# Twelve single blocks asked for four ahead at the end, wider loads at the start, and a shorter output chain

## What was changed

The last 12 blocks, not 4, are single transfers, and each of these waits until at most four blocks are asked for and not used. The activations come in four loads of twice the size. The bias table is laid out on the host with its zeros and comes in one load; nothing is cleared on the chip. At the end the first half's part of the channel sum is multiplied in the middle of the second half, ScalarE does its warming square root before it waits for the second half, and the second half of the output is stored from ScalarE's queue.

```diff
--- before.py
+++ after.py
@@ -98,7 +98,8 @@
 
 
 ROW = 4
-SINGLE = 4
+SINGLE = 12
+AHEAD = 4
 
 
 def transfers():
@@ -216,13 +217,12 @@
 
         raw_full = [sem(f"raw_full{s}") for s in range(RING)]
         chunks_used = sem("chunks_used")
-        x_loaded = [sem(f"x_loaded{g}") for g in range(8)]
+        x_loaded = [sem(f"x_loaded{g}") for g in range(4)]
         cols_in_s = sem("columns_loaded")
         late_in = sem("late_columns_loaded")
         tables_in = sem("bucket_tables_loaded")
         mats_in_s = sem("matrices_loaded")
         gf_in_s = sem("final_gain_loaded")
-        relb_clear = sem("bias_table_cleared")
         h_turned0 = sem("residual_turned")
         h_in = sem("residual_copied")
         gf_mm = sem("final_gain_spread")
@@ -295,21 +295,20 @@
         @block.sync
         def _(sp):
 
-            for g in range(8):
-                sp.dma_start(xT[:, 4 * g:4 * g + 4, :], xt[:, 4 * g:4 * g + 4, :]).then_inc(x_loaded[g], 16)
+            for g in range(4):
+                sp.dma_start(xT[:, 8 * g:8 * g + 8, :], xt[:, 8 * g:8 * g + 8, :]).then_inc(x_loaded[g], 16)
             for c, n in transfers():
-                if c + n > RING:
-                    sp.wait_ge(chunks_used, c + n - RING)
+                ahead = RING if c < CHUNKS - SINGLE else AHEAD
+                if c + n > ahead:
+                    sp.wait_ge(chunks_used, c + n - ahead)
                 sp.dma_start(raw[:, c % RING:c % RING + n, :].rearrange("p n w -> p (n w)"),
                              wstream[:, c:c + n, :].rearrange("p n w -> p (n w)")).then_inc(raw_full[c % RING], 16)
-            for m in range(2):
-                sp.wait_ge(out_ready[m], 1)
-                sp.dma_start(out[:, m, :], gf[:, m, :]).then_inc(out_done, 16)
+            sp.wait_ge(out_ready[0], 1)
+            sp.dma_start(out[:, 0, :], gf[:, 0, :]).then_inc(out_done, 16)
             sp.wait_ge(out_done, 32)
 
         @block.gpsimd
         def _(pool):
-            nc.gpsimd.memset(relb[:, :, :], 0.0).then_inc(relb_clear, 1)
             nc.gpsimd.memset(ones[:, :], 1.0).then_inc(ones_set, 1)
 
         @block.tensor
@@ -365,7 +364,7 @@
 
 
                 def task():
-                    pe.wait_ge(tables_in, 16 * (1 + BGROUP))
+                    pe.wait_ge(tables_in, 32)
                     if t >= 3:
                         pe.wait_ge(bias_out, t - 2)
                     for k in range(BIAS_KEYS * t, min(BIAS_KEYS * t + BIAS_KEYS, KEYS), BGROUP):
@@ -546,10 +545,14 @@
             pe.wait_ge(h1q_ready, 1)
             unit("out1", 0, 0, yc, free=(u_ready, 4), onto=h1q[:, 0, :], ready={0: (yc_ready, 1), 16: (yc_ready, 2)}, hooks={
                 4: [turn(7, sgc[:, 1, :], c_turned, (gate_c, 2))]})
-            unit("out1", 1, 1, yc, free=(sig_done, 4), onto=h1q[:, 1, :])
+
+            def first_sums():
+                pe.wait_ge(h2_squared, 1)
+                pe.wait_ge(gf_ready, 1)
+                nc.tensor.matmul(ps[:, 4, 0:1], mat("same_out"), ss2[:, 0:1], start=True, stop=False)
+
+            unit("out1", 1, 1, yc, free=(sig_done, 4), onto=h1q[:, 1, :], hooks={4: [first_sums]})
             pe.wait_ge(h2_squared, 2)
-            pe.wait_ge(gf_ready, 1)
-            nc.tensor.matmul(ps[:, 4, 0:1], mat("same_out"), ss2[:, 0:1], start=True, stop=False)
             nc.tensor.matmul(ps[:, 4, 0:1], mat("same_out"), ss2[:, 1:2], start=False, stop=True).then_inc(rms2_mm, 1)
 
         @block.vector
@@ -808,14 +811,11 @@
                 nc.scalar.activation(r[:, 2, :], r[:, 0, :], ACT.Sqrt).then_inc(root_ready, 1)
 
             act.dma_start(oh[:, :], oh_in).then_inc(tables_in, 16)
-            act.wait_ge(relb_clear, 1)
-            for j in range(BGROUP):
-                act.dma_start(relb[BUCKETS * j:BUCKETS * j + BUCKETS, :, PAIRS * j:PAIRS * j + PAIRS], relb_in)\
-                    .then_inc(tables_in, 16)
+            act.dma_start(relb[:, :, :], relb_in).then_inc(tables_in, 16)
             act.dma_start(mats[:, :, :], mats_in).then_inc(mats_in_s, 16)
             act.dma_start(cols[:, 0:EARLY], cols_in[:, 0:EARLY]).then_inc(cols_in_s, 16)
             for g in range(8):
-                act.wait_ge(x_loaded[g], 16)
+                act.wait_ge(x_loaded[g // 2], 16)
                 if g >= 2:
                     act.wait_ge(sq_added, g - 1)
                 nc.scalar.activation(sq[:, g % 2, :, :], xT[:, 4 * g:4 * g + 4, :], ACT.Square).then_inc(sq_ready, 1)
@@ -913,15 +913,17 @@
             act.wait_ge(gf_mm, 1)
             copy(gf[:, :, :], ps[:, 4:6, :], gf_ready)
             for m in range(2):
+                if m:
+                    act.wait_ge(h2_squared, m)
+                    nc.scalar.activation(warm[:, :], ones[:, 0:1], ACT.Sqrt)
                 act.wait_ge(chunks_used, end("out1", m))
-                if m:
-                    nc.scalar.activation(warm[:, :], ones[:, 0:1], ACT.Sqrt)
-                    act.wait_ge(h2_squared, m)
                 nc.scalar.activation(sqh, ps[:, m, :], ACT.Square, accum_out=ss2[:, m:m + 1]).then_inc(h2_squared, 1)
             root(4, root3)
             act.wait_ge(h2_gained, 2)
             act.wait_ge(rstd2_ready, 1)
             nc.scalar.activation(gf[:, 1, :], gf[:, 1, :], ACT.Copy, scale=root3[:, 2, :]).then_inc(out_ready[1], 1)
+            act.wait_ge(out_ready[1], 1)
+            act.dma_start(out[:, 1, :], gf[:, 1, :]).then_inc(out_done, 16)
 
 
 def buckets(rel):
@@ -982,7 +984,10 @@
 
     heads = np.arange(HEADS).reshape(2, 2, 4, 2).transpose(1, 0, 3, 2).reshape(2, PAIRS)
     sink = np.repeat(a["attn_sinks"][0][heads], OWN, 0)
-    relb = a["rel_bias"][:, heads.reshape(-1)].reshape(BUCKETS, 2, PAIRS)
+    relb = np.zeros((BGROUP, BUCKETS, 2, BGROUP, PAIRS), np.float32)
+    for j in range(BGROUP):
+        relb[j, :, :, j, :] = a["rel_bias"][:, heads.reshape(-1)].reshape(BUCKETS, 2, PAIRS)
+    relb = relb.reshape(P, 2, BGROUP * PAIRS)
     dww = a["dw_w"][0].reshape(TAPS, KB, P).transpose(2, 1, 0).reshape(P, KB * TAPS)
     gf = a["final_norm_g"].reshape(2, 4, STRIP).transpose(1, 0, 2).reshape(4, D // 4)
     gf = np.concatenate([(np.arange(4)[:, None] == np.arange(P)[None] // OUT).astype(np.float32), gf], 1)
```

## The computation

```python
h = concat([meta, x])
# layer 0: windowed attention and pooling, each gated
z = rms_norm(h, norm_g[0]) @ w_in_ab
q, k, v, gate_a, u_b, gate_b = split(z)
y_a = window_attention(q, k, v, rel_bias, sinks) * silu(gate_a)
y_b = multiscale_pool(u_b, w_pool, pool_scale) * silu(gate_b)
h = h + concat([y_a, y_b]) @ w_out_ab
# layer 1: gated causal convolution
z = rms_norm(h, norm_g[1]) @ w_in_c
val, glu_gate, gate_c = split(z)
h = h + (conformer_conv(val, glu_gate) * silu(gate_c)) @ w_out_c
return rms_norm(h, final_norm_g)[meta:]
```

## Where the time went without the edit

| what | value |
|---|---|
| time, median of 3 runs | 1438.68 us (1437.24 to 1439.08) |
| the profiled execution: its own time | 1437.78 us |
| its span on the slowest core (7) | 1436.0 us |
| spans of the 8 cores | 1428.6 to 1436.0 us |
| TensorE busy (matmuls) | 1016.1 us, 71% |
| VectorE, ScalarE busy | 191.1 us, 60.5 us |
| DMA, mean over the span | 340 GB/s, 488.25 MB |
| DMA rate in the 40th slice (35.9 us) of the span | 229 GB/s, the six slices before 342 to 348 |
| chain that ended last | DMA 69%, TensorE 30% |

### One profiled run, no edit

The page is one execution under the profiler, slowest core; times in us unless marked ns, Lnnn a source line. Parts: engine busy times, 40 slices in busy tenths (PEclk is TensorE's granted clock), DMA queues, the critical chain, the costliest instruction groups (busy, mean ns, idle before and its releaser), DMA issues.

```text
span 1436.0 us, 9842 instructions; the slowest of 8 cores (1428.6 to 1436.0 us)
## 1 busy us (share of the span) xinstructions
PE 1016.1 (71%) x4600; PEld 367.8 (26%) x4600; DVE 191.1 (13%) x250; ACT 60.5 (4%) x113; POOL 0.5 (0%) x6
## 2 busy tenths in 40 slices
PE   4889999987767776766777776666757754544554
PEld 3445455332222222222222222222214310111111
DVE  6340000621000000001005004022050100000000
ACT  3000000221000000000000000000000000000000
POOL 0000000000000000000000000000000000000000
PEclk9778888799988889889888888987776677766766
DMA  9999999999999999999999999999999999999996
GB/s 297 337 339 343 343 341 344 341 343 339 348 345 343 347 346 348 342 345 344 345 347 346 343 345 345 347 341 344 350 337 340 350 345 342 345 348 346 342 348 229
DMA packets 19376, 488.25 MB, mean 340 GB/s; under 512 B 2436, under 2 KB 2564, under 8 KB 4232
## 3 DMA queue, kind: packets, MB, share of 16 engines
q1 hardware_dynamic: 18432, 486.29, 98.2%
q10 hardware_dynamic: 904, 1.34, 0.3%
HBM read 487.10 MB, written 0.52 MB: 340 GB/s over the span
## 4 chain that ended last, share of the span: by engine, by line
DMA 69%; PE 30%; SPq 1%; ACT 0%; issue 0%; DVE 0%; ACTq 0%
DMA raw<-w_stream 69%; PE ps L345 24%; PE ps L447 2%; PE ps L449 1%; PE ps L450 1%; PE ps L466 1%; SPq L299 0%; SPq L303 0%; PE ps L387 0%; PE ps L400 0%; ACT logits L856 0%; PE ps L413 0%; PE ps L429 0%; ACT L856 0%; PE ps L414 0%
## 5 line engine op out<-in xcount | busy, mean ns | idle before, releaser
L345 PE MATMUL ps<-raw,own 128*64 128x512 f32 (+1 forms) x2304 | 580.5, 744 | 225.7 <-DMA raw<-w_stream 223.3
L345 PEld LDWEIGHTS ps<-raw,own 128*64 128x64 f32 (+1 forms) x2304 | 169.0, 158 | 606.6 <-issue 401.3
L345 PE MATMUL ps<-raw,work 128*64 128x512 f32 x800 | 210.8, 685 | 73.1 <-DMA raw<-w_stream 73.1
L345 PE MATMUL ps<-raw,q 128*32 128x512 f32 x512 | 93.0, 891 | 93.5 <-DMA raw<-w_stream 93.5
L345 PEld LDWEIGHTS ps<-raw,work 128*64 128x64 f32 x800 | 65.6, 156 | 210.1 <-issue 152.2
L345 PEld LDWEIGHTS ps<-raw,q 128*32 128x32 f32 x512 | 20.8, 155 | 164.0 <-DMA raw<-w_stream 97.8
L742 DVE SCALAR_TENSOR_TENSOR work<-ps,root,work 128x512 f32<-128x512 f32 x4 | 3.0, 750 | 284.4 <-ACT work L898 284.4
L753 DVE TENSOR_TENSOR work<-work,cols 128x3968 f32<-128x3968 f32 x8 | 34.3, 4292 | 43.3 <-ACT work L804 43.1
L447 PE MATMUL ps<-work,raw 128*128 128x208 f32 x128 | 34.4, 400 | 4.0 <-DMA raw<-w_stream 4.0
L755 DVE TENSOR_REDUCE work<-work 128x128 f32<-128x3968 f32 x8 | 34.3, 4286 | 0.3
L447 PEld LDWEIGHTS ps<-work,raw 128*128 128x128 f32 x128 | 27.5, 226 | 15.3 <-issue 10.1
(11 more groups left out here) (115 smaller groups left out, 276.8 us busy)
## 6 DMA issues: line engine op xcount, KB each, us to landing
raw<-w_stream SPq DMA_DIRECT2D x114, 4096.0 KB, 27.9
raw<-w_stream SPq DMA_DIRECT2D x4, 1024.0 KB, 27.2
work<-x_t SPq DMA_DIRECT2D x8, 416.0 KB, 11.9
cols<-cols_in ACTq DMA_DIRECT2D x1, 568.0 KB, 19.5
out_t<-bias SPq DMA_DIRECT2D x2, 256.0 KB, 2.2
mats<-mats_in ACTq DMA_DIRECT2D x1, 256.0 KB, 11.9
cols<-cols_in ACTq DMA_DIRECT2D x1, 256.0 KB, 13.1
oh<-one_hot ACTq DMA_DIRECT2D x1, 198.5 KB, 6.2
```

The source lines that it names most:

```text
L345: mm = nc.tensor.matmul(ps[rows * s:rows * s + rows, bank, :], stationary(kb, s), w, start=kb == 0 and onto is None, stop=kb == k_blocks - 1)
```

## Expected

The prediction took the weight stream to bound the kernel, TensorE waiting for every transfer in the last stage. Its terms, 4.2 - 0.5 - 0.6 - 0.3 = plus 2.8 us, gave 1441.5 us, between 1437.5 and 1445.0.

## Measured

Change in run time: +0.52%.

The kernel became slower by about half a percent: 1443.62 us, median of 6 runs (1443.18 to 1448.21), beside 1437.96 us for the kernel before (6 runs, 1436.63 to 1439.08). The ratio is 1.0052, 95% interval 1.0043 to 1.0062; it is formed from undisturbed runs, as all of these were, and is not the plain quotient of the medians (1.0039).

A forecast was written before the change was run, and what follows sets the result against it.

The forecast's parts named there:

- four blocks ahead nearly hold the pace: Last twelve blocks, after the gap: four blocks ahead, some 12 us, are enough to keep the stream's pace.
- the price of the gap: Last stage, block 444 to 459: the emptied queue makes it 39.4 us in place of 35.2, plus 4.2 us.
- the first block's products: Before block 448 is asked for: the queue stays empty for these products, 5.76/4 = 1.4 us.
- The start of a transfer: At block 448, into the empty queue: 2.2 us to land 256 KB, less 0.75 us of moving, so 1.5 us.
- The twelve blocks themselves: Blocks 448 to 459: 35.5 us at 354 GB/s, and about 1 us more for the slowest DMA engine.
- The drained transfer: Blocks 444 to 447: may land about 0.5 us sooner, as engines that finish leave bandwidth to the last.
- The chain to the output: At the end: one small product less (about 0.45 us) and some 0.15 us of ScalarE and store order, minus 0.6 us.
- The start: First 10 us of the kernel: wider packets may mend part of a poor rate, up to 1 us; 0.3 us taken off.
- The way to the other side: At the end: engines kept together, last block some 3 us sooner, about 1434.5 us; faster by over 0.2% had chance 0.11.

## Review

### Why the prediction was right in direction and too small

**The main cause** is that the stream's queue runs empty once. The rule lets block 448, the first of the last twelve, be asked for when block 444 is used, but 444 to 447 are one transfer with one semaphore, so by then all four have landed and nothing is on its way. A kernel that has only this one gap, and no limit behind it, took 1.0041 (1.0026 to 1.0056) of the time before and 53.2 us from TensorE's start on block 440 to its start on block 459 (mean of the 8 cores), where the whole change takes 53.5 and the kernel before 47.1. Of the 6.5 us between the last two, 4.8 are idle time of the DMA engines: 9.5 us in place of 4.7. The same limit of four, reached without the gap by making 444 to 447 single transfers, took 1.0001 (0.9990 to 1.0012), and the limit with its gap, put into the kernel before without the rest of the change, 1.0047 (1.0031 to 1.0064). Taking the limit away altogether gave 1.0002 (0.9993 to 1.0011).

**What the prediction had right:** that the queue empties there, why, and that four blocks ahead nearly hold the pace once the stream runs. The limit alone, without the gap, cost about 1 us of stream and nothing measurable in time.

**The step that failed is the price of the gap.** The time from block 444 to block 459 was put at 39.4 us in place of 35.2; the mean of the 8 cores was 42.7, in place of 34.95. Of the missing 3.3 us:

- The request for block 448 came later: 2.0 us after TensorE's start on 444, on every core, not the 1.4 us of the first block's products (0.6 us). The 1.4 us were the average over four blocks, and the first of them ran at a granted clock of 0.50 (1391.06 to 1392.80 us on core 0); in the kernel before, the request behind block 444 came as late (1392.03 to 1394.02 us on core 7).
- The start of a transfer was put at 1.5 us, and that held in the mean but on no single core: from the start of SyncE's request to the first packet four cores took 0.9 us and the other four 1.8 to 2.4, in the mean 1.5. The Trainium skill ("DMA: Bandwidth & Descriptors", Latency and other measured facts) gives about 0.6 us to the first byte on the queues of SyncE and ScalarE; counted from the end of SyncE's instruction, which lasts 0.33 us, the first four cores agree (0.6 us), and the others took 1.5 to 2.0.
- The twelve blocks themselves were put at the stream's pace, 35.5 us, and 1 us for the slowest DMA engine; from the first packet to the last block they took 39.2 (2.7 us, most of the miss). The prediction had the stream at full pace at once; in the first 20 us after the gap it moved 328, 308, 298 and 326 GB/s, and only then 343 (means of the cores over 5 us each). By these rates the slow stretch costs some 1.6 us, an estimate; and at 343 GB/s twelve blocks take 36.7 us, where the single stretch at 354 gave 35.5. A kernel in which block 448 alone has the wait shows the same (341, 304, 316, 331, then 340), so the look-ahead of four is not needed for it. An empty queue is not needed either: with the limit of four reached without a gap, every core had 5 us of 270 to 320 GB/s at a DMA share of 0.96 or more, after the share had dipped. Why the packets are slower after such a dip was not found out.

The 35.2 us that the price started from were not the stream's pace for twelve blocks, as the prediction read them; that they fit was a coincidence. In the kernel before, 2.2 of the 12.58 MB had already been moved when TensorE started on 444, and the DMA engines then stood idle for 4.7 us at the end (means of the cores). Draining the queue gives up that head start.

**The drained transfer landed earlier**, as foreseen, by 1.3 us rather than 0.5 (10.8 us from 440 to 444 in place of 12.1). That is a small return for the capacity that is lost meanwhile: on core 0 the share falls to 0.63, 0.34 and 0.19 in the six microseconds before the gap, and the engines idle 4.3 us from 440 to 444 (mean of the cores).

**The chain to the output was put at 0.6 us less, and brought nothing.** It did become shorter, by 0.5 us at equal clock (8.2 us from the last block to the end, against 8.7 with the old chain behind the same blocks). But with blocks 3.2 us apart and 1.9 us of work on each, TensorE's granted clock stayed at 0.50, that is 1.2 GHz, from 1405 us on (core 0), and the last block's products took 1.93 to 1.94 us on seven of eight cores. In the kernel before the last blocks come in a burst, and they took 1.06 to 1.93 us, 1.4 in the mean. The two cancel: 8.01 us before, 8.10 after, mean of the cores. It does not take the gap: with twelve single blocks and no limit the products of the last one took 1.85 us in the mean, and the way to the end 8.28.

**The start was put at 0.3 us less, and brought nothing.** The first 10 us moved 200 GB/s in place of 178 on the slowest cores, but that compares two cores: on core 0 alone the changed kernel and the three runs that share its start moved 200 to 225 GB/s, the kernel before 217, and the kernel before with the limit put in, which starts as it does, 186. Block 12 starts at 70.3 us in both kernels, mean of 8 cores.

Term by term: the sum said 4.2 - 0.5 - 0.6 - 0.3 = 2.8 us; measured were 7.8 - 1.3 + 0.1 + 0 = 6.6 us in the traces. The price of the gap is the term that was too small. (The time was put at 1441.5 us and came to 1443.62; between the medians lie 5.7 us.)

**The way to the other side** that the prediction named, engines kept together and a tidier end, is real: the end leaves about 1.3 us of the stream unused, where the kernel before leaves 4.7 (shares of 0.49 and 0.02 over its last stretches). But the time saved at the end is spent where the look-ahead shrinks, also without the gap (with the limit reached without a gap, shares of 0.74 and 0.64 there, and a time of 1.0001).

### What to carry to other kernels

When a look-ahead is cut, compare it with the transfer that is on its way at that moment: if the new depth is no larger than that transfer, and it has one semaphore, the queue must run empty (only the case of four and four was run). An emptied queue costs more than the wait that shows: the engines that finish early idle before it (here shares of 0.63, 0.34, 0.19), nothing moves in it (3.3 to 4.7 us), and the stream is slow behind it (about 315 GB/s over 20 us, in place of 343). A chain made 0.5 us shorter behind the last product is worth something only if that product keeps its clock.

### What the runs showed of the hardware

- After a restart from an empty queue the stream moved 328, 308, 298 and 326 GB/s in successive stretches of 5 us, then 343 (changed kernel, means of the 8 cores), at a share near 1; a dip of the share to 0.64 was followed by 287 GB/s at 1.00. Busy DMA engines are thus no proof of full rate. In steady stretches it moved 341 to 347 GB/s; the Trainium skill ("DMA: Bandwidth & Descriptors", Specifications) puts the limit of a core's memory reads at about 358 GB/s, and these stretches stay under it.
- From SyncE's request into an empty queue to the first packet one core of each pair of neighbours (0 and 1, 2 and 3, and so on) took 0.9 to 1.0 us and the other 1.4 to 2.4, in all three kernels that empty the queue. Why was not tested.
- Single blocks, with rows of 8 KB in place of 32 KB, ran at 341 to 347 GB/s (the changed kernel without the limit, slowest core), as groups of four do in the kernel before (342 to 348).
- The DMA engines of a core finish a group apart, as read from their mean share: it starts to fall 6 to 7 us before the last part of the group has landed (0.94 from 1382 to 1384, 0.63 from 1384 to 1386, landing at 1391).
